# Scores of the sparse mixer as plain fp32 on row halves of the array, without splitting keys and queries

**Profiler page.** The page is one execution under the profiler, slowest core; times in us unless marked ns, Lnnn a source line. Parts: engine busy times, 40 slices in busy tenths (PEclk is TensorE's granted clock), DMA queues, the critical chain, the costliest instruction groups (busy, mean ns, idle before and its releaser), DMA issues.

```text
span 158.3 us, 2195 instructions; the slowest of 8 cores (153.3 to 158.3 us)
## 1 busy us (share of the span) xinstructions
PE 142.4 (90%) x828; PEld 110.5 (70%) x828; DVE 83.3 (53%) x212; ACT 67.5 (43%) x131; POOL 1.7 (1%) x11
## 2 busy tenths in 40 slices
PE   7494999399999999999999999999999999999820
PEld 7383957199596849597847669777799897848510
DVE  0425492746283460224448774383987849632183
ACT  3417570654705240506325541537736445460160
POOL 4000000000000000000000000000000000000000
PEclk9959999956999999999999999999999999999995
DMA  5799999994092979957868275490582300031002
GB/s 105 169 351 290 371 291 290 337 327 165 9 306 69 285 213 269 330 193 262 264 223 220 88 168 230 28 348 22 147 308 81 121 11 4 0 110 23 0 0 66
DMA packets 9401, 28.08 MB, mean 177 GB/s; under 512 B 1584, under 2 KB 2352, under 8 KB 9392
## 3 DMA queue, kind: packets, MB, share of 16 engines
q1 hardware_dynamic: 9248, 27.95, 57.2%
q10 hardware_dynamic: 144, 0.00, 0.0%
HBM read 27.69 MB, written 0.26 MB: 177 GB/s over the span
## 4 chain that ended last, share of the span: by engine, by line
PE 74%; DMA 10%; SPq 6%; DVE 3%; ACT 2%; issue 1%; DVEq 0%
PE ps L932 17%; PE ps L888 16%; PE ps L890 14%; PE ps L889 14%; DMA raw<-in_w_narrow 10%; SPq L279 3%; PE ps L1003 2%; PE ps L980 2%; PE ps L969 2%; SPq L283 2%; PE ps L1059 1%; PE ps L1007 1%; PE ps L1038 1%; ACT L426 1%; DVE sq L650 1%
## 5 line engine op out<-in xcount | busy, mean ns | idle before, releaser
L888 PE MATMUL ps<-w_h,x_h 128*128 128x384 f32 (+1 forms) x112 | 44.5, 398 | 4.7 <-DVE w_l L562 2.4
L890 PE MATMUL ps<-w_l,x_h 128*128 128x384 f32 (+1 forms) x112 | 42.1, 376 | 0.0
L889 PE MATMUL ps<-w_h,x_l 128*128 128x384 f32 (+1 forms) x112 | 42.0, 375 | 0.0
L888 PEld LDWEIGHTS ps<-w_h,x_h 128*128 128x128 f32 x112 | 22.4, 200 | 12.1 <-issue 5.2
L890 PEld LDWEIGHTS ps<-w_l,x_h 128*128 128x128 f32 x112 | 22.3, 199 | 2.0
L889 PEld LDWEIGHTS ps<-w_h,x_l 128*128 128x128 f32 x112 | 22.5, 201 | 1.4
L562 DVE TENSOR_TENSOR w_l<-raw,w_h 128x1024 fp32r<-128x1024 f32 (+2 forms) x16 | 17.0, 1064 | 5.9 <-ACT w_h L340 5.9
L340 ACT ACTIVATE w_h<-raw 128x1024 fp32r<-128x1024 f32 (+2 forms) x16 | 14.9, 929 | 4.6 <-DMA raw<-in_w_narrow 4.6
L932 PE MATMUL ps<-raw,xs 128*64 128x512 f32 x64 | 15.9, 608 | 0.0
L658 DVE SCALAR_TENSOR_TENSOR x_l<-xraw,gpre,x_h 128x512 fp32r<-128x512 f32 x8 | 5.7, 750 | 13.2 <-ACT x_h L408 13.2
L357 ACT ACTIVATE pt_h<-ps 128x512 fp32r<-128x512 f32 x8 | 4.8, 598 | 12.5 <-PE ps L1003 12.5
(11 more groups left out here) (185 smaller groups left out, 205.6 us busy)
## 6 DMA issues: line engine op xcount, KB each, us to landing
raw<-in_w_wide SPq DMA_DIRECT2D x40, 512.0 KB, 6.4
raw<-in_w_narrow SPq DMA_DIRECT2D x7, 384.0 KB, 11.5
xraw<-in_xt SPq DMA_DIRECT2D x3, 512.0 KB, 11.1
xraw<-in_xt SPq DMA_DIRECT2D x2, 256.0 KB, 5.9
cst<-in_consts SPq DMA_DIRECT2D x1, 480.0 KB, 7.7
raw<-in_w_narrow SPq DMA_DIRECT2D x2, 192.0 KB, 5.1
gpost<-in_post_g SPq DMA_DIRECT2D x1, 256.0 KB, 3.6
x_own<-in_xo SPq DMA_DIRECT2D x1, 256.0 KB, 4.1
```

Of the source, the lines that this page charges most:

```text
L888: T.matmul(dst, r32(lh), r32(rh_), start=first, stop=False)
L889: T.matmul(dst, r32(ll), r32(rh_), start=False, stop=False)
L890: return T.matmul(dst, r32(lh), r32(rl), start=False, stop=last)
```

**Starting point.**

| what | us |
|---|---|
| time, median of 3 runs (lowest, highest) | 160.55 (159.92, 160.78) |
| the profiled execution's own time | 160.43 |
| its span on the slowest core (core 3) | 158.3 |
| spans of the 8 cores | 153.3 to 158.3 |
| TensorE busy (matmul) | 142.4 (90%), 828 instructions |
| VectorE busy | 83.3 (53%), 212 instructions |
| ScalarE busy | 67.5 (43%), 131 instructions |
| longest waits of TensorE | 2.7 for the sum of squares (from 28.5 to 31.2 us), 2.4 and 2.3 for weight splits |
| mean granted TensorE clock, by core | 0.945 to 0.984 of full speed |

**Computes.**

```python
def rope_tables(positions):
    inv = 1.0 / (ROPE_THETA ** (jnp.arange(0, ROPE_DIMS, 2, dtype=jnp.float32) / ROPE_DIMS))
    ang = positions.astype(jnp.float32)[..., None] * inv
    return jnp.cos(ang), jnp.sin(ang)
...
        qa = apply_rope(q_a.reshape(B, S, G, R, D).transpose(0, 2, 3, 1, 4), cos, sin)
        kc = compress_blocks(apply_rope(kv(k_cmp), cos, sin), cmp_k_pos[layer], cmp_k_w1[layer], cmp_k_w2[layer])
...
        s = jnp.einsum('bgrqd,bgcd->bgrqc', qb, k_cmp).astype(jnp.float32) * scale   # on compressed keys
...
        s2 = jnp.einsum('bgrqd,bgqnld->bgrqnl', qb, ksel).astype(jnp.float32) * scale  # on selected blocks
...
        o_win, _ = banded_attention(qa, apply_rope(kv(k_win), cos, sin), kv(v_win), SWA_WINDOW - 1)
        g = jax.nn.sigmoid(gate_a.astype(jnp.float32)).reshape(B, S, 3, G, R).transpose(2, 0, 3, 4, 1)[..., None]
        o_a = (g[0] * o_cmp + g[1] * o_slc + g[2] * o_win).astype(x.dtype)
```

**Patch.** The keys and rotated queries of mixer A and the compressed keys are copied out of PSUM whole (`kt_sb`, `qt_sb`, `kbd`) in place of high and low parts, so ScalarE still reads them and VectorE's subtractions for the low parts are gone. A set of scores is two plain fp32 matmuls, one per key group, each on 64 rows of the array, in place of six fp32r ones; the compressed scores are two plain fp32 matmuls over 128 rows in place of six. TensorE waits for the copies only. In VectorE's list two guards go as well: the angle block, without `if p == 3:`, stands under `if 3 <= p < 15:`, and the gate block, which stood behind the two subtractions under `if p == 5:`, now stands at the end of the block `if p == 3:`.

```diff
...
@@ -320,8 +320,7 @@
             for t in (qbd_h, qbd_l):
                 G.memset(t[:, :, :], 0.0)
             G.memset(h1vt[:, :, :, :], 0.0)
-            G.memset(kbd_h[:, :], 0.0)
-            G.memset(kbd_l[:, :], 0.0).then_inc(zeroed, 1)
+            G.memset(kbd[:, :], 0.0).then_inc(zeroed, 1)
 
         @block.scalar
         def _(act):
@@ -358,9 +357,9 @@
                 else:
                     A.activation(r32(ptd_h[:, n - 8, :]), ps[:, weights_bank(n), 0:KEYS], ACT.Copy).then_inc(pt_hi, 1)
 
-            def k_high(i):
+            def read_keys(i):
                 act.wait_ge(k_tr, i + 1)
-                A.activation(r32(kt_h[:, i, :]), ps[:, 6 - i, :], ACT.Copy).then_inc(k_hi, 1)
+                A.activation(kt_sb[:, i, :], ps[:, 6 - i, :], ACT.Copy).then_inc(kt_read, 1)
 
             def kb_high(i):
                 act.wait_ge(kb_tr, i + 1)
@@ -429,8 +428,8 @@
                     act.wait_ge(zeroed, 2)
                     for g in range(2):
                         rows = slice(HD * g, HD * g + HD)
-                        last = A.activation(r32(kbd_h[rows, CP * g:CP * g + NB]), ps[rows, 2, NB * g:NB * g + NB], ACT.Copy)
-                    last.then_inc(c_hi, 1)
+                        last = A.activation(kbd[rows, CP * g:CP * g + NB], ps[rows, 2, NB * g:NB * g + NB], ACT.Copy)
+                    last.then_inc(kc_read, 1)
                 if p == 10:
                     pt_high(1)
                 if p == 11:
@@ -473,11 +472,11 @@
                     A.activation(tab[:, :, :, :], red[:, :, :, :], ACT.Sin).then_inc(table, 1)
                 if p == 4:
                     act.wait_ge(q_tr, 1)
-                    A.activation(r32(qt_h[:, :, :]), ps[:, 6, 0:256].rearrange("p (j s) -> p j s", j=4), ACT.Copy)\
-                        .then_inc(q_hi, 1)
+                    A.activation(qt_sb[:, :, :], ps[:, 6, 0:256].rearrange("p (j s) -> p j s", j=4), ACT.Copy)\
+                        .then_inc(qt_read, 1)
                 if p == 5:
-                    k_high(0)
-                    k_high(1)
+                    read_keys(0)
+                    read_keys(1)
                 if p == 6:
                     act.wait_ge(q_tr, 1)
                     read_aux("zb", stack[:, 0, :], ps[:, 4, :], rh[:, 0:1])
@@ -577,10 +576,6 @@
                         last = V.tensor_copy(f[HD * half:HD * half + HD, :, :, g], src[:, half])
                 last.then_inc(f_built, 1)
 
-            def k_low(i):
-                dve.wait_ge(k_hi, i + 1)
-                V.tensor_tensor(r32(kt_l[:, i, :]), ps[:, 6 - i, :], kt_h[:, i, :], ALU.subtract).then_inc(k_lo, 1)
-
             def kb_low(i):
                 dve.wait_ge(kb_hi, i + 1)
                 V.tensor_tensor(r32(kbt_l[:, i, :]), ps[:, i % 2, 0:KEYS], kbt_h[:, i, :], ALU.subtract).then_inc(kb_lo, 1)
@@ -661,7 +656,6 @@
             for p in range(1, 16):
                 if 3 <= p < 15:
                     split_low(p + 1)
-                if p == 3:
 
                     dve.wait_ge(p_load, 16)
                     dve.wait_ge(c_load, 16)
@@ -683,12 +677,6 @@
                 if p == 5:
                     block_build(0, 7)
                 if p == 9:
-                    dve.wait_ge(c_hi, 1)
-                    for g in range(2):
-                        rows = slice(HD * g, HD * g + HD)
-                        last = V.tensor_tensor(r32(kbd_l[rows, CP * g:CP * g + NB]), ps[rows, 2, NB * g:NB * g + NB],
-                                               kbd_h[rows, CP * g:CP * g + NB], ALU.subtract)
-                    last.then_inc(c_done, 1)
                     norm(0)
                     mask(2)
                     mask(3)
@@ -700,7 +688,7 @@
                 if p == 11:
                     mask(6)
                     mask(7)
-                    dve.wait_ge(q_hi, 2)
+                    dve.wait_ge(q_hi, 1)
                     for a in range(2):
                         rows = slice(HD * a, HD * a + HD)
                         last = V.tensor_tensor(r32(qbd_l[rows, :, HD * a:HD * a + HD]),
@@ -755,13 +743,6 @@
                             .then_inc(k_rope, 1)
                         if t:
                             dve.wait_ge(k_rope, t)
-                if p == 4:
-                    dve.wait_ge(q_hi, 1)
-                    V.tensor_tensor(r32(qt_l[:, :, :]), ps[:, 6, 0:256].rearrange("p (j s) -> p j s", j=4), qt_h[:, :, :],
-                                    ALU.subtract).then_inc(q_lo, 1)
-                if p == 5:
-                    k_low(0)
-                    k_low(1)
 
                     dve.wait_ge(gate_exp, 1)
                     link(V.tensor_scalar(gates[:, :], gates[:, :], 1.0, None, ALU.add))
@@ -914,7 +895,7 @@
                     if c == 0 and kind == "v":
                         pe.wait_ge(k_evac, t + 1)
                     if c == 0 and kind == "kb" and t == 0:
-                        pe.wait_ge(k_lo, 2)
+                        pe.wait_ge(kt_read, 2)
                         pe.wait_ge(z_done, 2)
                     if c == 0 and kind == "vb":
                         pe.wait_ge(kb_evac, t + 1)
@@ -974,13 +955,10 @@
                 jj, b = m // 2, m % 2
                 if m:
                     pe.wait_ge(s_masked, 2 * m)
-                for q, k in ((qt_h, kt_h), (qt_l, kt_h), (qt_h, kt_l)):
-                    for g in range(2):
-                        rows = slice(HD * g, HD * g + HD)
-                        last = T.matmul(ps[:, g, :], r32(q[rows, 2 * jj:2 * jj + 2, :].rearrange("p j s -> p (j s)")),
-                                        r32(k[rows, b, :]), start=q is qt_h and k is kt_h, stop=k is kt_l)
-                        if k is kt_l:
-                            last.then_inc(s_mm, 1)
+                for g in range(2):
+                    rows = slice(HD * g, HD * g + HD)
+                    T.matmul(ps[:, g, :], qt_sb[rows, 2 * jj:2 * jj + 2, :].rearrange("p j s -> p (j s)"), kt_sb[rows, b, :],
+                             start=True, stop=True).then_inc(s_mm, 1)
 
             def scores_dilated(i):
                 three(ps[:, i % 2, 0:KEYS], qbd_h[:, i, :], qbd_l[:, i, :], kbt_h[:, i, :], kbt_l[:, i, :], True, True)\
@@ -1076,7 +1054,7 @@
                     pe.wait_ge(gate_exp, 1)
                     compressed_transposed(7, k_sb)
                 if (p, s) == (5, 1):
-                    pe.wait_ge(q_lo, 1)
+                    pe.wait_ge(qt_read, 1)
                     keys_transposed(0)
                     keys_transposed(1)
                 if (p, s) == (6, 2):
@@ -1085,7 +1063,7 @@
                     fold_heads(7, stack[:, 1, :]).then_inc(z_tr, 1)
                 if (p, s) == (7, 1):
                     pe.wait_ge(aux_read, 3)
-                    pe.wait_ge(k_lo, 1)
+                    pe.wait_ge(kt_read, 1)
                     fold_heads(6, stack[:, 0, :]).then_inc(z_tr, 1)
                 if (p, s) == (8, 1):
                     pe.wait_ge(v_lo, 4)
@@ -1104,14 +1082,13 @@
                 if (p, s) == (9, 0):
                     scores(1)
                 if (p, s) == (9, 1):
-                    pe.wait_ge(c_done, 1)
+                    pe.wait_ge(kc_read, 1)
                     pe.wait_ge(f_built, 2)
 
                     for jj in range(2):
                         qc = slice(2 * jj, 2 * jj + 2)
-                        last = three(ps[:, 3, 2 * CP * jj:2 * CP * (jj + 1)],
-                                     qt_h[:, qc, :].rearrange("p j s -> p (j s)"),
-                                     qt_l[:, qc, :].rearrange("p j s -> p (j s)"), kbd_h[:, :], kbd_l[:, :], True, True)
+                        last = T.matmul(ps[:, 3, 2 * CP * jj:2 * CP * (jj + 1)],
+                                        qt_sb[:, qc, :].rearrange("p j s -> p (j s)"), kbd[:, :], start=True, stop=True)
                     last.then_inc(cs_mm, 1)
                 if (p, s) == (9, 2):
                     transposed(0)
@@ -1134,7 +1111,7 @@
                     pe.wait_ge(q_rope, 2)
                     fold_heads(2, stack[:, 1, :]).then_inc(q_tr, 1)
                 if (p, s) == (11, 3):
-                    pe.wait_ge(q_lo, 2)
+                    pe.wait_ge(q_lo, 1)
                     transposed(4)
                 if (p, s) == (12, 0):
                     outputs(4)
@@ -1166,7 +1143,7 @@
                 if (p, s) == (13, 1):
                     outputs(7)
                     pe.wait_ge(cs_done, 1)
-                    pe.wait_ge(c_done, 2)
+                    pe.wait_ge(c_done, 1)
                     for jj in range(2):
                         last = T.transpose(ps[0:2 * CP, 4, P * jj:P * jj + P], cs[:, jj].rearrange("p g c -> p (g c)"),
                                            ident)
```

More of the change, by code:

```diff
@@ L147, in hymba_kernel @@
         gate_raw = sb("gate_raw", [P, NC, NG])
-        kt_h, kt_l = sb("kt_h", [P, 2, S]), sb("kt_l", [P, 2, S])
+        kt_sb = sb("kt_sb", [P, 2, S])
         v_h, v_l = sb("v_h", [P, NT, 2 * P]), sb("v_l", [P, NT, 2 * P])
```

(8 more changed lines are left out.)

**Outcome.** Run time went up by 10.8%.

The changed kernel took 179.69 us (median of 4 runs, 178.19 to 186.69) against 160.67 us (median of 4 runs) before. Ratios leave out runs in which one die took over 1% longer at a lower clock, or that lay over 1.5% above the fastest; of the changed kernel's six runs that leaves two (176.92 and 179.40 us), without the profiled one of 178.19 us. The ratio is 1.108, with a 95% interval of 1.091 to 1.125; times 160.67 us it gives 178.1 us, give or take 2.7. The kernel is slower by about 17.4 us.

A forecast was written before the change was run, and what follows sets the result against it. TensorE was taken to bound the kernel from 31 us to the output. 160.5 + 4.3 (stall) + 3.4 (clock) + 8 (angles) + 0.2 (scores) was given as 176.5 us, range 168 to 183; slower 93%.

The forecast's parts named there:

- The price of the scores: Score matmuls: four sets cost 0.4 us more together if row halves overlap, compressed scores give back 0.2; otherwise add 3.5.
- the subtractions taken from VectorE: VectorE's low-part subtractions, about 2.5 us in all: removing them ends no wait of TensorE.
- The stall before stage 5: Gate arithmetic ahead of weight tile 5's split: TensorE starts stage 5 near 54.5 in place of 50.24, +4.3 us.
- The clock behind the stall: After TensorE's idle wait before stage 5: a clock loss like the earlier one, 3.4 us.
- The repeated angles: Angle block run twelve times, 3.24 us each: room up to stage 8, about +8 us in stages 9 to 14.
- The floor of +4 us by amount: Stages 9 to 14: VectorE's work becomes 56.4 us against TensorE's 52.2, so at least +4 us.
- The strongest way to the other side: Both moved blocks cost TensorE nothing, only the score price is left: 160.7 us; within 0.5% was given 4%.

**Why the prediction was right, and where its terms were off.**

The main cause of the slowdown is not the scores. It is VectorE's program order, which the change altered in two places by dropping a guard: the block that computes the rotation angles runs in each of stages 3 to 14 in place of stage 3 alone, and the gate block runs in stage 3 in place of stage 5. With both guards put back and the plain fp32 scores kept, the kernel took 159.97 us, 0.9992 (0.9946 to 1.0037) of the kernel before. The early gates alone added 6.3 us (166.27), the repeated angles in stages 9 to 14 alone 12.1 us (172.06). Added to 159.97 they give 178.4 us, where 178.1 is the time before times the measured ratio, with 2.7 us of noise to either side. So the two costs add up as far as can be told.

**The price of the scores: right.** It was forecast that four score sets would cost 0.4 us more, if row halves overlap as column halves do, less 0.2 us for the compressed scores. A set took 1.06 us against 0.92 and the stretch around the sets 56.73 us against 56.44. The Trainium skill, page "TensorE: Matmul & The Clock Gate", section "Part 3: Packing small matmuls — row/col tiling", says that matmuls on different row groups of the array run concurrently; by that rule the halves overlap, and the trace agrees: two matmuls of 512 columns took 1.06 us, where two in sequence would take 1.8 us, an estimate from 20 of 128 columns that took 4.49 us. That six fp32r matmuls become two gains nothing here, because a plain fp32 matmul takes over three times as long as an fp32r one (1.06 us for two, 0.92 for six); and the subtractions taken from VectorE had ended no wait of TensorE. They were 2.2 us of work, not 2.5.

**The stall before stage 5: right, to 0.1 us.** The gate block now stands ahead of the split of a weight tile that TensorE needs. The forecast was +4.3 us, from the end of ScalarE's gates, the arithmetic and one weight split. The trace shows 4.38 us on all eight cores. The gate arithmetic itself needs under 1 us; its place, a wait for something late ahead of that split, costs the rest.

**The clock behind the stall: right in kind, too large.** It was forecast at 3.4 us, from 7.8 us at a clock of 0.56 after an idle stretch earlier in the kernel before. With the gates early, TensorE ran at 0.50 of full speed, the lower of its two levels (1.2 of 2.4 GHz), for about 4.7 us and lost 2.2 us: the same work took 4.70 us, and 2.52 with TensorE kept busy through the wait. Kept busy, the kernel took 163.90 us against 166.27. The length of the earlier fall was not a measure for this one. The forecast also had no second fall: in the changed kernel five of the eight cores went to the lower level once more after a later stall of 2.7 us, and on the slowest core the stretch from stage 9 to the output projection took 69.1 us, against 67.4 us on a core that stayed at full clock.

**The repeated angles: right in kind, too small.** The forecast took VectorE to have room up to stage 8, and it had: angles in stages 3 to 8 gave 160.22 us, a ratio of 1.0014 (0.9968 to 1.0061). For stages 9 to 14 it reckoned at least +4 us from the amount of work and +8 with delay by order. It was 12.1 us; this is the term that was mis-sized most. The size of the delay was guessed, and no second fall of the clock was in it: with the angles in stages 9 to 14 the stretch from stage 9 to the projection took 69.2 us on the slowest core, whose clock fell, and 67.5 us on a core whose clock stayed at 1.00, so some 1.7 us belong to the clock. With the same blocks in the same stages, but where VectorE had been waiting, the kernel took 164.60 us, so 7.5 of the 12.1 us, the 1.7 us of the clock among them, came from where they stood. Behind the weight split a block of over 3 us comes ahead of the subtractions and norms that the next transposes and products wait for: TensorE stood idle 9.45 us in that stretch, and 3.30 us with the blocks moved.

The floor of +4 us by amount did not bear out. The forecast added the blocks to VectorE's 37.4 us and set 56.4 against TensorE's 52.2, in a stretch that ends at 135.4 us, 4 us ahead of the projection. Up to the projection, with both guards back, TensorE has 56.7 us of work and VectorE 39.55 us; VectorE was busy 55.9 us with the six blocks behind the splits and 54.7 us with them moved. Counting each of the six blocks as the 3.24 us for which it holds the engine gives 59.0 us, an estimate by which amount alone explains at most 2.3 us. The 4.6 us that the moved blocks still cost were not taken apart further.

The sum was given as 176.5 us; its terms as written add to 176.4. That it came near the measured time is in part luck: the clock was put 1.2 us too high (3.4 for 2.2) and the angles 4.1 us too low (8 for 12.1).

The strongest way to the other side, that the moved blocks hide in idle time and only the scores' price is left (160.7 us), is about what the kernel gives with the guards back, 159.97 us; with the guards gone it did not come about.

**What to carry to other kernels.**

Read a change by what it does to each engine's program order, not only by the work that it names: two lines of guards cost 17 us where the new arithmetic cost nothing that could be measured. Ask of each block in an in-order list what stands behind it and who waits for that; 16 us of useless work was free where the engine had room, and 19 us of it cost 12.1 us or 4.6 us depending on its place within the same stages. A wait for a late result belongs behind everything whose input is already there.

**What the runs showed of the hardware.**

A fall of TensorE's clock after a wait is not decided by the wait's length alone. In the changed kernel the stall of 4.38 us was followed by the lower level on all eight cores (0.66 to 0.69 over the next 5 us). The later stall lasted 2.7 to 2.8 us on each of them, with the same work around it; over the next 7 us core 0 showed a clock of 1.00 and core 1 one of 0.57:

```profile
127.79:134.79 7.00, 7.00 (x49) 6.37 (x49) 5.55 (x16) 3.15 (x6) 0.00 (x0) 1.00 0.00 0
127.03:134.03 7.00, 7.00 (x29) 6.45 (x30) 4.05 (x12) 2.80 (x5) 0.00 (x0) 0.57 0.00 0
```

```profile
99.14:105.19 6.05, 6.05 (x36) 4.10 (x37) 2.61 (x9) 2.00 (x5) 0.00 (x0) 0.72 0.14 21
125.64:132.64 7.00, 7.00 (x49) 6.37 (x49) 5.54 (x16) 3.15 (x6) 0.00 (x0) 1.00 0.00 0
```

The first line stands behind a wait of 1.66 us, the second behind one of 2.79 us. The Trainium skill, page "TensorE: Matmul & The Clock Gate", section "What's actually happening", says that the gate knows two levels and that its monitor runs freely, not in step with the kernel, so that the point of change varies from run to run. The traces agree in so far as equal stalls ended differently on different cores.
